# Neighbourhood mixer: each head's scores from its own 64 rows, the two heads into two PSUM banks

## Chip, cores and metric

The kernel runs on one core of a Trainium2 chip. The metric is the device time of one execution in microseconds (us). The kernel before takes 2350.06 us as the median of three runs (2348.45 to 2350.55).

## The reference, cut to what matters

A two-layer encoder trunk runs over two groups of tokens (512 and 256 tokens, 1024 wide) in float32. Layer 0 has two other attention mixers and a mixture of experts. Layer 1 has the neighbourhood attention that is changed here (mixer C), and a second mixture of experts. Tokens lie on a grid 64 wide; a query sees a window of 8 rows by 16 columns, with a learned bias.

```python
def mixer_c(u, rpb):                       # u: (B, S, 3 * 16 heads * 64)
    u = u.reshape(Bn, rows, GRID_W, 3, C_HEADS, HEAD_DIM)
    q, k, v = u[:, :, :, 0], u[:, :, :, 1], u[:, :, :, 2]
    ...
    def attend_row(r):
        ...
        s = jnp.einsum('bjqhd,bwjchd->bhjqwc', qr, kr).astype(jnp.float32) * scale
        ...
        s = jnp.where(mask, s + bias[None], NEG_INF)
        p = jax.nn.softmax(s.reshape(Bn, C_HEADS, n_cb, C_COL_BLOCK, wr * C_KEY_COLS), axis=-1).reshape(shp)
        o = jnp.einsum('bhjqwc,bwjchd->bjqhd', p.astype(v.dtype), vr)
```

The sum over `d` in the first einsum (the scores) has 64 terms for each head.

## The kernel before

The program has eight phases in a row, each ended by a barrier: first norm, mixers A and B, router, experts, **mixer C** (phase "c", from 1288 to 1651 us of the span), router, experts. Phase c works on 16 heads as 8 pairs of heads. `q` and `k` of a pair lie as 128 rows, 64 for each head, by 768 tokens (`TOK`). Four couples of two pairs (`par` 0 and 1) follow each other: three in a loop, the fourth written out; between couples the v projection of the next couple runs (`pe_v`, `v_blocks`).

A pair is ten units (`units_c`), each a block of queries against its near key tiles. Units 0 and 5 hold both heads, with 256 keys each. Units 1 and 2 are head 0 and head 1 of one block, with 384 keys, and so are units 3 and 4. Units 6 to 9 are the shorter group (64 queries, both heads) with 128, 192, 192 and 128 keys.

`TurnedAttention` runs the units as a software pipeline, where each engine has its order written out. At step j:

- The tensor engine (`pe`, L574) computes the scores of unit j (L583) into PSUM bank j % 2, the heads side by side in the columns. Then it runs a third of a projection block of the next pair (`during`, up to step 11: 9, 9 or 6 matmuls at L736), then the transposes of unit j-2 (L596), then, if unit j-3 closes a block, the products with v (L608). The products write head 0 to the output's partitions 0 to 63 and head 1 to 64 to 127, as matmuls of 128 rows by 64 columns.
- The vector engine (`dve`, L613) runs the pieces of `during` (at step 2 and, but in the last couple, at step 8 the low half of a weight split, L1511; in the second pair of a couple at step 5 that of v, L1521; at steps 6 and 12 copies of the next pair's q and k). Then it adds the bias and takes the maximum of unit j (L629, an instruction and a read of its accumulator for each head), which ends the use of the score bank and signals `negated`. It waits for the scores, and for the transposes of unit j-2, since the biased scores go into one of two buffers. Then come the reciprocal and scaling of unit j-1 (L638, L642, signal `scaled`), and the copy of a finished block (L648).
- The scalar engine (`act`) copies transposes out (L661), takes exponents (L669), and runs its own pieces of `during`.

A score matmul uses all 128 rows of the array. So that only one head counts, `q` is stored twice, `c(2, TOK)`: copy h holds head h in its own 64 rows and zeros in the other 64. `dve_early` writes the zeros at the start of phase c, and `split_heads` copies each half block of q out of PSUM as two instructions of 64 rows. A float32 matmul stands in the trace as two passes.

Of the kernel before, what the change touches and what calls it, by code (L numbers as in the profile page):

```python
# [30 lines left out]
HD = 64  # L31
# [35 lines left out]
def after(n):  # L67

    return n + 3
# [87 lines left out]
def program(nc, x_in, gains, w_a, w_qb, w_kvb, w_out, w_c, t5, onehot, rpb, router, w_gate, w_up, w_down,  # L157
            final_g, ident_in, col_mask, q_table, rope_in, token_numbers, y_out):
    es = ExitStack()
    with es:  # L160
# [381 lines left out]
        class TurnedAttention:  # L542
# [5 lines left out]

            def __init__(self, name, probs, pT, bias):
                self.name, self.bias = name, bias
                self.probs, self.pT = probs, pT
                self.scored = slots(f"{name}_scored")
                self.negated = slots(f"{name}_negated")
                self.exped = slots(f"{name}_exped")
                self.inverted = slots(f"{name}_den_inverted")
                self.scaled = slots(f"{name}_probs_scaled")
                self.turned = slots(f"{name}_turned_p")
                self.pT_in = slots(f"{name}_pT_in")  # L560
                self.summed = slots(f"{name}_summed")
                self.o_in = slots(f"{name}_o_in")
# [8 lines left out]
            def group_of(self, units, j):  # L571
                return sum(u.last for u in units[:j])

            def pe(self, pe, units, u0, g0, scores, v, beside=None, during={}):  # L574
                n = len(units)
                for j in range(n + 3):
                    if j < n:
                        u = units[j]
                        pe.wait_ge(self.negated if self.bias else self.exped, after(u0 + j - 2))
                        for i, h in enumerate(u.heads):  # L580
                            passes = scores(u, h)
                            for k, (q, keys) in enumerate(passes):
                                last = pe.matmul(score_ps[:u.nq, j % 2, u.cols(i)], q, keys, start=(k == 0), stop=(k == len(passes) - 1))  # L583
                        last.then_inc(self.scored, 1)
                    elif beside:
                        beside(j - n)
                    if j in during:
                        during[j]()
                    if 2 <= j <= n + 1:
                        u, b = units[j - 2], j % 2  # L590
                        pe.wait_ge(self.scaled, after(u0 + j - 2))
                        pe.wait_ge(self.pT_in, after(u0 + j - 4))
                        if u.kt < P:
                            settle(pe)
                        for i in range(len(u.heads) * len(u.tiles)):
                            last = pe.transpose(pT_ps[:u.kt, b, i * u.nq:(i + 1) * u.nq],  # L596
                                                self.probs[:u.nq, b, i * u.kt:(i + 1) * u.kt], ident[:u.nq, :u.nq])
                        last.then_inc(self.turned, 1)
                    if 3 <= j <= n + 2 and units[j - 3].last:
                        u, g = units[j - 3], g0 + self.group_of(units, j - 3)  # L600
                        pe.wait_ge(self.pT_in, after(u0 + j - 3))
                        pe.wait_ge(self.o_in, after(g - 2))
                        settle(pe)
                        heads = [(k, i, h) for k in self.group(units, j - 3) for i, h in enumerate(units[k].heads)]
                        for m, t in enumerate(u.tiles):
                            for k, i, h in heads:
                                at = (i * len(u.tiles) + m) * u.nq
                                last = pe.matmul(o_ps[h * HD:(h + 1) * HD, self.group_of(units, j - 3) % 2, :u.nq],  # L608
                                                 v(u, h, t), self.pT[:u.kt, k % 4, at:at + u.nq],
                                                 start=(m == 0), stop=(m == len(u.tiles) - 1))  # L610
                        last.then_inc(self.summed, 1)

            def dve(self, dve, units, u0, g0, bias, out, beside=None, during={}):  # L613
                n = len(units)
                for j in range(n + 4):
                    if j in during:
                        during[j]()
                    if j < n:
                        u, b = units[j], j % 2
                        dve.wait_ge(self.scored, after(u0 + j))  # L620
                        if self.bias:
                            dve.wait_ge(self.turned, after(u0 + j - 2))
                            settle(dve)
                            for i, h in enumerate(u.heads):
                                bb = bias(u, h)
                                s, o = score_ps[:u.nq, b, u.cols(i)], self.probs[:u.nq, b, u.cols(i)]
                                if len(bb.shape) == 3:
                                    s, o = (y.rearrange("p (b c) -> p b c", b=bb.shape[1]) for y in (s, o))
                                last = dve.tensor_tensor_reduce(o, s, bb, -1.0, HIGH, ALU.add, ALU.min, nmax[:u.nq, j, i:i + 1])  # L629
                            last.then_inc(self.negated, 1)  # L630
                        else:
                            dve.tensor_reduce(nmax[:u.nq, j, :len(u.heads)],
                                              score_ps[:u.nq, b, :u.nk * len(u.heads)].rearrange("p (h k) -> p h k", k=u.nk),
                                              AX.X, ALU.max, negate=True).then_inc(self.negated, 1)
# [112 lines left out]
        def copy_to(dst, src, scale=None):  # L747
            def copy(eng, bank):
                if eng.engine == mybir.EngineType.Activation:
                    return eng.activation(dst, src(bank), ACT.Copy, scale=1.0 if scale is None else scale)  # L750
                if scale is None:
                    return eng.tensor_copy(dst, src(bank))  # L752
                return eng.tensor_scalar(dst, src(bank), scale, None, ALU.mult)
            return copy

        def split_heads(q, scale):


            def copy(eng, bank):
                for h in range(2):  # L760
                    r = slice(h * HD, (h + 1) * HD)
                    last = copy_to(q(h)[r], lambda bank: bank[r, 0:HALF], scale)(eng, bank)
                return last
            return copy

        def cols(a, b, rows=P):
# [618 lines left out]
        class MixerC:  # L1385
# [4 lines left out]
            def __init__(self):  # L1390
                c = Carve()
                self.w = c(DC, 2 * P)
                more = Carve(ARENA - DC * D + 4 * 512)
                self.q = [c(2, TOK), more(2, TOK)]
                self.k = [c(TOK), more(TOK)]
                self.wv = more(DC, 2 * P)
                self.v = c(2 * NB, 2 * P)
# [2 lines left out]
                self.mask = c(7, CB)  # L1400
                c = Carve(C_PARTS_AT - 16 - DC * 2 * P)
                self.w1 = Carve(c.at)(DC, 2 * P)
                self.att = TurnedAttention("c", c(2, 512), Carve(ARENA - DC * D)(4, 512), bias=True)
                assert c.at <= C_PARTS_AT
                self.proj = Project("c")
                self.zeroed = sem("c_zeroed")
                self.units = units_c()
                self.tiles = 2 * NB
                self.windows_out = sem("c_windows_out")
# [28 lines left out]

            def copies(self, par):
                q, k = self.q[par], self.k[par]  # L1440
                out = [split_heads(lambda h, s=s: q[:, h, s:s + HALF], self.scale) for s in (0, HALF)]
                out += [copy_to(k[:, s:s + HALF], cols(0, HALF)) for s in (0, HALF)]
                return out

# [126 lines left out]
            def pe_pair(self, pe, c, par, last=False):  # L1571
# [4 lines left out]
                def piece(j):  # L1576
                    n, third = divmod(j, 3)

                    def next_qk():
                        if third == 0 and n % 2 == 0:  # L1580
# [5 lines left out]
                q, k = self.q[par], self.k[par]  # L1586
                v = lambda u, h, t: self.v[:u.kt, t, (2 * par + h) * HD:(2 * par + h + 1) * HD]
                self.att.pe(pe, self.units, len(self.units) * pair, self.tiles * pair,
                            lambda u, h: [(run_c(q[:, h], u.tile), run_c(k, u.tiles[0], len(u.tiles)))],
                            v, during={} if last else {j: piece(j) for j in range(12)})  # L1590

            def pe_v(self, pe, c):
# [23 lines left out]
                self.att.act(act, self.units, n * pair, self.tiles * pair, during={} if last and par else during)  # L1616

            def act(self, act):
                act.wait_ge(self.zeroed, 1)
                copies = self.copies(0) + self.v_copies()  # L1620
                for i in (0, 2):
                    self.proj.out_one(act, copies, 0, i)
# [6 lines left out]
                    self.proj.out(act, 0, copies, 6 * c + 6, first=4)  # L1629
                for par in range(2):  # L1630
                    self.act_pair(act, C_PAIRS // 2 - 1, par, last=True)

            def dve_early(self, dve):

                dve.memset(self.q[0], 0.0)
                dve.memset(self.q[1], 0.0).then_inc(self.zeroed, 1)

            def dve_pair(self, dve, c, par, last=False):
                n, h0, copies = len(self.units), 6 * c + (4 if par == 0 else 6), self.copies(1 - par)
# [10 lines left out]
                             lambda u: tokens_c(aT[:, pair], u.tile), during={} if last and par else during)  # L1650

            def dve(self, dve):
                dve.wait_ge(self.zeroed, 1)
                copies = self.copies(0) + self.v_copies()
                for i in (1, 3):
                    self.proj.out_one(dve, copies, 0, i)
# [859 lines left out]
        @block.vector  # L2516
        def _(dve):
            run(dve, {"mix0": [mix_a.dve_early, first_norm.dve], "a": [mix_a.dve], "b": [mix_b.dve], "mid0": [mids[0].dve],
                      "moe0": [experts.dve(0), tails[0].dve_first], "c": [tails[0].dve_lo_made, mix_c.dve_early, mix_c.dve],
                      "mid1": [mids[1].dve], "moe1": [experts.dve(1), tails[1].dve_last]})  # L2520

        @block.gpsimd
# [106 lines left out]
```

## Time and profile before

| what | value |
|---|---|
| median of 3 runs | 2350.06 us |
| the profiled execution: its time, its span | 2351.68 us, 2349.9 us |
| TensorE (PE) busy over the span | 2172.6 us (92%) |
| VectorE (DVE) busy | 1508.3 us (64%) |
| ScalarE (ACT) busy | 1293.0 us (55%) |
| phase c, from its first projection to the last copy | 1288.1 to 1650.6 us |

Times are us from the start of the span unless ns is written. PE is a matmul, PEld the load of its stationary operand. A matmul's row is longer than the distance to the next one's start, since matmuls are pipelined; distances between starts tell what one costs in a stream. In the timeline, "x4" says that four instructions of one line are merged, and a bracket gives the engine's idle time before the row and what ended it.

### The profile page before, as it was taken

How to read it: one execution, taken by the hardware profiler on the slowest of the kernel's cores; microseconds unless marked ns; L12 is line 12 of the kernel's file. 1: busy time of each engine (PE TensorE's matmuls, PEld its weight loads, DVE VectorE, ACT ScalarE, POOL GpSimd, SP SyncE). 2: the span in 40 equal slices, each digit the busy share in tenths (PEclk: the TensorE clock that was granted, in tenths of full speed). 3: DMA queues.
4: the chain of work that ended last, by engine and by line, in shares of the span. 5: the costliest groups of instructions: out<-in, count | busy, mean ns of one | idle time of the engine just before them, and what ended most of it. 6: DMA issues, size and time to landing. Idle time of an engine off the chain costs nothing. (4 is left out here: it accounts for less than half of the span.)

```text
span 2349.9 us, 32682 instructions
## 1 busy us (share of the span) xinstructions
PE 2172.6 (92%) x11688; PEld 1652.9 (70%) x11688; DVE 1508.3 (64%) x2073; ACT 1293.0 (55%) x1629; POOL 294.0 (13%) x242
## 2 busy tenths in 40 slices
PE   4998999998969999999996999999969999999997
PEld 3787886666846777777764988887756777777774
DVE  4223124556378898898885345444477889889886
ACT  4234143445246777777775334344436777767774
POOL 1000023000001122112203010010000221221210
PEclk9998998999979999999997999999979999999998
DMA  3301104000179999999982111111149999999993
GB/s 133 88 30 48 57 11 157 23 12 1 76 288 395 390 383 383 391 388 383 386 302 103 42 50 42 42 31 73 45 184 400 387 388 391 384 387 391 384 390 138
DMA packets 139604, 503.89 MB, mean 214 GB/s; under 512 B 14935, under 2 KB 23511, under 8 KB 136196
## 3 DMA queue, kind: packets, MB, share of 16 engines
q1 hardware_dynamic: 132292, 477.39, 52.8%
q0 software_dynamic: 6944, 24.38, 4.5%
q8 instruction: 50, 0.82, 0.1%
q10 hardware_dynamic: 288, 1.05, 0.1%
q14 instruction: 30, 0.25, 0.0%
HBM read 472.77 MB, written 31.52 MB: 215 GB/s over the span
## 5 line engine op out<-in xcount | busy, mean ns | idle before, releaser
L2051 DVE TENSOR_TENSOR w_lo<-arena,w_hi_more 128x2048 fp32r<-128x2048 f32 x192 | 431.3, 2286 | 121.5 <-ACT w_hi_more L2047 121.5
L2051 DVE TENSOR_TENSOR w_lo<-arena,w_hi 128x2048 fp32r<-128x2048 f32 x192 | 433.0, 2284 | 22.3 <-ACT w_hi L2047 19.7
L2047 ACT ACTIVATE w_hi<-arena 128x2048 fp32r<-128x2048 f32 x192 | 356.0, 1905 | 21.6 <-PE proj_ps L2065 12.6
L2047 ACT ACTIVATE w_hi_more<-arena 128x2048 fp32r<-128x2048 f32 x192 | 356.4, 1903 | 3.7 <-DMA arena<-w_up 3.3
L750 ACT ACTIVATE arena<-proj_ps 128x512 f32<-128x512 f32 (+6 forms) x78 | 40.1, 514 | 237.7 <-PE proj_ps L736 224.3
L2065 PE MATMUL proj_ps<-w_lo,x_hi 128*96 128x512 f32 x512 | 161.6, 397 | 0.0
L2065 PE MATMUL pT_ps<-w_lo,h_hi 128*96 128x512 f32 x512 | 161.1, 396 | 0.0
L2065 PE MATMUL score_ps<-w_lo,x_hi 128*96 128x512 f32 x512 | 159.7, 393 | 0.0
L661 ACT ACTIVATE arena<-pT_ps 128x512 f32<-128x512 f32 (+3 forms) x140 | 74.9, 535 | 146.1 <-PE pT_ps L596 145.5
L752 DVE COPY arena<-proj_ps 128x256 f32<-128x256 f32 (+6 forms) x44 | 22.5, 511 | 171.5 <-PE proj_ps L736 169.2
L2065 PE MATMUL proj_ps<-w_hi_more,x_lo 128*96 128x512 f32 x368 | 114.9, 393 | 0.0
L2065 PE MATMUL score_ps<-w_hi,x_lo 128*96 128x512 f32 x368 | 114.8, 393 | 0.0
L2065 PE MATMUL score_ps<-w_hi,x_hi 128*96 128x512 f32 x368 | 114.7, 392 | 0.0
L2065 PE MATMUL proj_ps<-w_hi_more,x_hi 128*96 128x512 f32 x368 | 114.6, 392 | 0.0
L2065 PEld LDWEIGHTS proj_ps<-w_lo,x_hi 128*96 128x96 f32 x512 | 83.9, 164 | 36.5 <-issue 0.3
L2065 PEld LDWEIGHTS pT_ps<-w_lo,h_hi 128*96 128x96 f32 x512 | 83.5, 163 | 36.3
L2065 PEld LDWEIGHTS score_ps<-w_lo,x_hi 128*96 128x96 f32 x512 | 82.6, 161 | 35.7
L2268 POOL COPY moe_scatter_idx<-idxT 96x1 uint32 (+1 forms) x30 | 5.5, 182 | 812.5 <-ACT arena L2144 812.5
L736 PE MATMUL proj_ps<-n_hi,c_qk_hi 128*128 128x384 f32 x256 | 102.2, 399 | 3.8 <-POOL n_lo L336 3.8
L583 PE MATMUL score_ps<-arena 128*128 128x256 f32 (+4 forms) x328 | 98.8, 410 | 7.1 <-DVE arena L752 4.8
L736 PE MATMUL proj_ps<-n_hi,a_hi 128*128 128x256 f32 (+1 forms) x288 | 99.5, 346 | 0.0
L736 PE MATMUL proj_ps<-n_lo,a_hi 128*128 128x256 f32 (+1 forms) x288 | 98.3, 341 | 0.0
(249 smaller groups left out, 4830.8 us busy)
## 6 DMA issues: line engine op xcount, KB each, us to landing
arena<-w_gate SPq DMA_DIRECT2D x128, 1024.0 KB, 8.5
arena<-w_up SPq DMA_DIRECT2D x128, 1024.0 KB, 8.2
arena<-w_down SPq DMA_DIRECT2D x128, 1024.0 KB, 6.7
aT<-w_a SPq DMA_DIRECT2D x12, 1024.0 KB, 4.9
arena<-w_c SPq DMA_DIRECT2D x12, 1024.0 KB, 4.8
arena<-w_out SPq DMA_DIRECT2D x2, 4096.0 KB, 16.3
residual_rows<-x SPq DMA_DIRECT2D x12, 512.0 KB, 2.6
arena<-residual_rows SPq DMA_DIRECT2D x6, 1024.0 KB, 7.3
```

What stands on the lines that cost most here:

```text
L583: last = pe.matmul(score_ps[:u.nq, j % 2, u.cols(i)], q, keys, start=(k == 0), stop=(k == len(passes) - 1))
L661: act.activation(self.pT[:u.kt, (j - 2) % 4, :w], pT_ps[:u.kt, b, :w], ACT.Copy).then_inc(self.pT_in, 1)
L736: last = pe.matmul(out(bank), a, b, start=(c == 0 and k == 0), stop=(c == n - 1 and k == 2))
L750: return eng.activation(dst, src(bank), ACT.Copy, scale=1.0 if scale is None else scale)
L752: return eng.tensor_copy(dst, src(bank))
L2047: act.activation(self.hi(run, i), self.raw[:, slot], ACT.Copy).then_inc(self.w_hi, 1)
L2051: dve.tensor_tensor(self.lo(run, i), self.raw[:, self.raw_slot(run, i)], self.hi(run, i).bitcast(F32), ALU.subtract).then_inc(self.w_lo, 1)
L2065: last = pe.matmul(bank[:CAP, half], a[:, c], w[:, j, half * 512:(half + 1) * 512], start=(c == 0 and n == 0), stop=(c == DC - 1 and n == 2))
L2268: pool.tensor_copy(self.scatter_idx[:CAP, :], idxT[:CAP, bass.ds(e, 1)]).then_inc(self.relisted, 1)
```

## The change

The scores of mixer C are computed from the 64 rows of a head alone: stationary and moving operand are rows 0 to 63 for head 0 and rows 64 to 127 for head 1. Head 0 writes bank 0 of the scores and head 1 bank 1, and the two heads' matmuls are issued one behind the other. Since a step fills both banks, it waits until the vector engine is done with the unit before (`negated` of unit j-1, where the kernel before waits for unit j-2). Units 1 and 2 are scored together at step 1, units 3 and 4 at step 3. The zeros, their semaphore and the split copies go: q is one array of 128 rows, copied by one instruction for each half. Mixer B uses the same class without the new flag.

```diff
+            def pe_scores_by_head(self, pe, units, u0, j, scores):
+
+                if units[j].heads[0]:
+                    return
+                pe.wait_ge(self.negated, after(u0 + j - 1))
+                settle(pe)
+                for u in units[j:j + 3 - len(units[j].heads)]:
+                    for h in u.heads:
+                        q, keys = scores(u, h)
+                        last = pe.matmul(score_ps[:u.nq, h, :u.nk], q, keys, start=True, stop=True)
+                    last.then_inc(self.scored, 1)
+
+            def scores_of(self, u, j, i):
+
+                return score_ps[:u.nq, u.heads[i], :u.nk] if self.by_head else score_ps[:u.nq, j % 2, u.cols(i)]
...
-                    if j < n:
+                    if j < n and self.by_head:
+                        self.pe_scores_by_head(pe, units, u0, j, scores)
+                    elif j < n:
...
-                                s, o = score_ps[:u.nq, b, u.cols(i)], self.probs[:u.nq, b, u.cols(i)]
+                                s, o = self.scores_of(u, j, i), self.probs[:u.nq, b, u.cols(i)]
...
-        def split_heads(q, scale):
-
-
-            def copy(eng, bank):
-                for h in range(2):
-                    r = slice(h * HD, (h + 1) * HD)
-                    last = copy_to(q(h)[r], lambda bank: bank[r, 0:HALF], scale)(eng, bank)
-                return last
-            return copy
...
-                self.q = [c(2, TOK), more(2, TOK)]
+                self.q = [c(TOK), more(TOK)]
...
-                out = [split_heads(lambda h, s=s: q[:, h, s:s + HALF], self.scale) for s in (0, HALF)]
+                out = [copy_to(q[:, s:s + HALF], cols(0, HALF), self.scale) for s in (0, HALF)]
...
-                            lambda u, h: [(run_c(q[:, h], u.tile), run_c(k, u.tiles[0], len(u.tiles)))],
+                            lambda u, h: (run_c(q[h * HD:(h + 1) * HD], u.tile), run_c(k[h * HD:(h + 1) * HD], u.tiles[0], len(u.tiles))),
...
-            def dve_early(self, dve):
-
-                dve.memset(self.q[0], 0.0)
-                dve.memset(self.q[1], 0.0).then_inc(self.zeroed, 1)
```

## Rows read from the trace of the kernel before

**Rows 1.** Busy time by stretch: start:end, length, each engine, granted clock, DMA.
```profile
1288.10:1325.15 37.05, 35.84 (x240) 35.67 (x241) 7.01 (x9) 5.06 (x8) 4.66 (x6) 0.95 0.19 68
...
1414.69:1449.40 34.71, 33.49 (x249) 28.38 (x249) 19.06 (x71) 16.78 (x47) 4.76 (x6) 1.00 0.09 31
1449.40:1485.48 36.08, 33.66 (x248) 28.32 (x248) 20.82 (x71) 18.47 (x48) 4.76 (x6) 1.00 0.21 68
...
1628.00:1650.60 22.60, 17.14 (x152) 11.32 (x152) 13.32 (x67) 13.52 (x42) 0.00 (x0) 0.99 0.38 163
```

**Rows 2.** Groups by shape in two pairs: count, busy us, mean ns, idle before.
```profile
L583 PE MATMUL score_ps<-arena 128*128 128x256 f32 x16 | 4.3, 392 | 1.6 <-DVE arena L752 1.6
...
L583 PE MATMUL score_ps<-arena 128*64 128x128 f32 x16 | 2.4, 273 | 0.0
```

**Rows 3.** Timeline of PE in the first pair of a couple.
```profile
1421.55 0.81 PE L583 MATMUL score_ps<-arena 128*128 128x384 f32 x2
...
1427.42 1.03 PE L583 MATMUL score_ps<-arena 128*128 128x256 f32 x4
...
1429.77 0.88 PE L608 MATMUL o_ps<-arena 128*64 128x128 f32 x12
1430.47 0.60 PE L583 MATMUL score_ps<-arena 128*64 128x128 f32 x4
...
1432.70 0.49 PE L596 MATMUL pT_ps<-ident,arena 128*128 128x128 f32 x3
1433.12 0.86 PE L583 MATMUL score_ps<-arena 128*64 128x192 f32 x4
...
1434.20 0.34 PE L736 MATMUL proj_ps<-n_lo,c_qk_hi 128*128 128x384 f32 x1
1434.37 0.34 PE L736 MATMUL proj_ps<-n_hi,c_qk_lo 128*128 128x384 f32 x1
...
1436.83 0.81 PE L583 MATMUL score_ps<-arena 128*64 128x192 f32 x4
...
1439.64 0.60 PE L583 MATMUL score_ps<-arena 128*64 128x128 f32 x4
```

**Rows 4.** Timeline of DVE in the same pair: the row that ends each unit's bias.
```profile
1422.38 0.08 DVE L629 DVE_READ_ACCUMULATOR2_ANT nmax<- 128x1 f32 x1
...
1430.71 0.08 DVE L629 DVE_READ_ACCUMULATOR2_ANT nmax<- 128x1 f32 x1
...
1433.80 0.08 DVE L629 DVE_READ_ACCUMULATOR2_ANT nmax<- 64x1 f32 x1
...
1436.92 0.07 DVE L629 DVE_READ_ACCUMULATOR2_ANT nmax<- 64x1 f32 x1
...
1440.69 0.08 DVE L629 DVE_READ_ACCUMULATOR2_ANT nmax<- 64x1 f32 x1
```

**Rows 5.** Timeline of the second pair of the couple, around step 6.
```profile
1465.20 0.60 PE L583 MATMUL score_ps<-arena 128*64 128x128 f32 x4
...
1468.53 0.08 DVE L629 DVE_READ_ACCUMULATOR2_ANT nmax<- 128x1 f32 x1
...
1469.20 0.55 PE L596 MATMUL pT_ps<-ident,arena 128*128 128x128 f32 x3 [1.61 <-DVE arena L642]
```

**Rows 6.** Timeline of the last pair: a score matmul that waits for DVE.
```profile
1629.98 0.08 DVE L629 DVE_READ_ACCUMULATOR2_ANT nmax<- 128x1 f32 x1
...
1630.12 0.91 PE L583 MATMUL score_ps<-arena 128*128 128x384 f32 x2 [0.38 <-DVE nmax L629]
```

**Rows 7.** Groups by shape in two pairs: copies of q and k.
```profile
L753 DVE TENSOR_SCALAR arena<-proj_ps 64x384 f32<-64x384 f32 x4 | 2.2, 552 | 0.0
...
L752 DVE COPY arena<-proj_ps 128x384 f32<-128x384 f32 x2 | 1.1, 548 | 0.0
```

**Rows 8.** Timeline of DVE at the start of phase c.
```profile
1290.13 1.34 DVE L1636 MEMSET arena<- 128x1536 f32 x1 [0.27 <-issue]
...
1298.53 1.12 DVE L753 TENSOR_SCALAR arena<-proj_ps 64x384 f32<-64x384 f32 x2 [7.07 <-PE proj_ps L736]
```

More of the change, by code:

```diff
@@ L542, in program, with __init__ @@
         class TurnedAttention:
-            def __init__(self, name, probs, pT, bias):
-                self.name, self.bias = name, bias
+            def __init__(self, name, probs, pT, bias, by_head=False):
+                self.name, self.bias, self.by_head = name, bias, by_head
                 self.probs, self.pT = probs, pT
@@ L1402, in __init__ @@
                 self.w1 = Carve(c.at)(DC, 2 * P)
-                self.att = TurnedAttention("c", c(2, 512), Carve(ARENA - DC * D)(4, 512), bias=True)
+                self.att = TurnedAttention("c", c(2, 512), Carve(ARENA - DC * D)(4, 512), bias=True, by_head=True)
                 assert c.at <= C_PARTS_AT
                 self.proj = Project("c")
-                self.zeroed = sem("c_zeroed")
                 self.units = units_c()
@@ L1618, in act @@
             def act(self, act):
-                act.wait_ge(self.zeroed, 1)
                 copies = self.copies(0) + self.v_copies()
@@ L1652, in dve @@
             def dve(self, dve):
-                dve.wait_ge(self.zeroed, 1)
                 copies = self.copies(0) + self.v_copies()
@@ L2518, in _ @@
             run(dve, {"mix0": [mix_a.dve_early, first_norm.dve], "a": [mix_a.dve], "b": [mix_b.dve], "mid0": [mids[0].dve],
-                      "moe0": [experts.dve(0), tails[0].dve_first], "c": [tails[0].dve_lo_made, mix_c.dve_early, mix_c.dve],
+                      "moe0": [experts.dve(0), tails[0].dve_first], "c": [tails[0].dve_lo_made, mix_c.dve],
                       "mid1": [mids[1].dve], "moe1": [experts.dve(1), tails[1].dve_last]})
```

## The prediction

> **What bounds the kernel now.** I read the busy times by stretch first. In the first pair of a couple PE is busy 33.49 of 34.71 us, in the second 33.66 of 36.08, while DVE has 19.06 and 20.82 and ACT less [rows 1]. So PE sets the length of these seven pairs, and any time that it saves or waits is time of the kernel. The last pair has no projections beside it: PE is busy 17.14 of 22.60 us there, and the chain through DVE and ACT decides.
>
> Second, the groups by shape, for what a score costs. A pass of 128 columns: four take 0.60 us with the tail of the last (0.273) in it, so (0.60 - 0.273) / 3 = 0.109 us from start to start. One of 256 columns: (1.03 - 0.392) / 3 = 0.213 [rows 2, 3]. It goes with the columns, about 0.85 ns each; 192 make 0.163 and 384 make 0.325. The reader should see that 64 stationary columns (the shorter group) cost as much as 128: only streamed columns count.
>
> Third, the timelines of PE and DVE in one pair, for the distance between the end of a unit's bias on DVE and the start of the next score on PE. Today PE is always ahead there, because it only waits for the unit before the last.
>
> **The change part by part.** *Score passes.* A pair has 4 head-units of 256 columns in this sense (2 units, 2 heads), 4 of 384, 4 of 128 and 4 of 192, two passes each: 8 x (0.213 + 0.325 + 0.109 + 0.163) = 6.5 us on PE. With two heads on separate halves of the rows, the passes may run side by side. No row of before has two halves of the rows at work. The nearest one has two halves of the columns: the products of L608, 12 passes of 128 columns in 0.88 us, (0.88 - 0.272) / 11 = 0.055 us each against 0.109 for the same width in a score [rows 3]. That is a full factor of two. Bounds: no overlap, 0 us; full, 3.25 us less per pair. I take full, because that row has the same float32 passes and the same order of heads.
>
> The Trainium skill, TensorE: Matmul & The Clock Gate, section "Measured speedup vs the span model", measured 3.07-fold for four row tiles where four would be ideal. By that share (an estimate) two heads would gain 1.54-fold, 2.3 us per pair in place of 3.25, and the sum below would be 7.6 us higher. The column row here shows no such loss, and I go by the row.
>
> *Changes of shape.* Where the shape of a matmul changes from 128 by 128 to another, the stream breaks. Three transposes, four score passes (128 by 64) and a projection start between 1432.70 and 1434.20 (second projection): 1.50 us. Without breaks they would take 3 x 0.109 + 4 x 0.163 + 0.17 = 1.15 [rows 3]. So in and out cost 0.35 us, 0.175 for each. Before, the scores of units 0 to 5 have the shape of their neighbours, and those of units 6, 8 and 9 follow products of their own shape. After, all stand alone: by the order of a step (score, projection, transposes, products) I count one more break at step 0, two each at steps 1, 3 and 5, and one each at steps 6, 8 and 9, ten in all (at steps 2 and 4 nothing is scored, at step 7 the count stays). 10 x 0.175 = 1.75 us per pair. Below: 0, if a change to row halves drains nothing; above: 3.5, if it costs twice as much. I take the measured one.
>
> *The new wait.* At step j PE waits for the bias of unit j-1, and everything behind it waits too: the projection third, the transposes of unit j-2 (for which ACT's copy waits) and the products. That bias itself waits for the transposes that PE issues near the end of step j-1, or for a weight split ahead of it on DVE. So the gap between score start and end of bias in the rows of before is the stall after [rows 3, 4]:
> step 3: 1422.46 - 1421.55 = 0.91 (bias of unit 2, behind the weight split);
> step 5: the same pattern, 0.91 (score row at 1427.42; the bias row is not shown twice);
> step 6: 1430.79 - 1430.47 = 0.32 (products cover the rest);
> step 7: 1433.88 - 1433.12 = 0.76;
> step 8: 1436.99 - 1436.83 = 0.16;
> step 9: 1440.77 - 1439.64 = 1.13 (behind the second weight split).
> At step 1 the 1.6 us of projection cover the bias of unit 0. Sum 4.19. From the signal to the matmul 0.06 us pass (1630.06 to 1630.12), the one case of before where a score waits for DVE [rows 6]; six times, 0.36. The two weight splits hang on ACT, not on PE, so PE's own saving ahead of steps 3 and 9 turns into more waiting there; I add 0.3. Together 4.85 us per pair. Bounds: nothing below 3.2, if the splits come 0.8 us earlier at both places; 6 above.
>
> First pair of a couple (four times): -3.25 + 1.75 + 4.85 = +3.35 us.
>
> Second pair (three times): the split of v puts the bias of unit 5 so late that it ends at 1468.61, when PE stood at 1465.20 with the next score. Already 0.97 late from step 5, PE now stops 3.41 + 0.06 - 0.97 = 2.5 us at step 6 instead of 0.38, and in return the transposes behind, which waited 1.61 us for the scaling, no longer wait [rows 5]. That adds 2.5 - 0.38 - 1.61 = 0.5: +3.85 us.
>
> Last pair: PE has room, but units 1 and 2 can be scored only after the bias of unit 0, and DVE has their bias ahead of the first scaling. In before that bias starts straight behind, at 1630.0 [rows 6]; after it waits for 0.06 + 0.75 of matmuls and about 0.4 of tail and signal. Of these 1.2 us some return in the gaps that follow; I take +1, between 0 and 3.
>
> *Copies and zeros.* Two copies of 64 rows on DVE cost 0.55 us each, one of 128 rows the same 0.55, so DVE saves 0.55 us per pair, ACT about as much [rows 7]. They stand at DVE's step 6 and ACT's step 3, where the engine then waits for PE's transposes or DVE's bias: nothing. The zeros (two of 1.34 us) run at the start of the phase in front of 7.07 us in which DVE waits for the first projection [rows 8]: nothing. No DMA is moved.
>
> Sum: 4 x 3.35 + 3 x 3.85 + 1 = 13.4 + 11.6 + 1 = +26 us. The terms hang together (a later PE finds more of its inputs ready), and I take off 2: +24. The profiled execution took 2351.68 us, 1.6 above the median; so 2351.7 + 24 = 2375.7 there, and 2350 + 24 = 2374 as a median.
>
> **The rivals.** A difference of 0.2% (4.7 us) is about what a measurement of this kernel can tell from none.
>
> *The row halves do not overlap.* Then the 3.25 us stay and eight pairs lose 26 us more, less what the last pair hides: about 2398. The column row speaks against it; that no row has two row halves speaks for it.
>
> *The waits are covered, and the kernel is faster.* If the bias of unit j-1 is done when PE comes to step j, a pair gets -3.25 + 1.75 = -1.5, seven pairs -10: 2340. It decides at a mean stall of 0.25 us over the six places (1.5 / 6). Four of the six rows show three times that and more, with no work in between that would grow; against it.
> The Trainium skill, TensorEngine Tiling (Array Packing), section "Theoretical Speedup", gives up to 2x for a contraction of 64 or less; taken alone, with neither breaks nor waits, that is 8 x 3.25 = 26 us: 2324. Its "Gotcha 1: PSUM Pressure" (row tiles need different banks) points the other way, to the lost second buffer. No row of before shows either.
>
> *The terms cancel.* With free breaks and 3.2 us of waiting, a pair loses nothing: 2345 to 2355.
>
> *The clock falls.* PE's idle time per pair grows from 1.2 to about 6 us. In the phase's first stretch, after an idle start, the mean granted clock is 0.95 over 37 us: 0.05 x 37 / 0.5 = 3.7 us at the lower of its two levels (1.2 of 2.4 GHz), 1.9 us lost [rows 1]. One such lapse in each of seven pairs would add 13 us: 2387, more if it lasts. The last pair, with PE busy 76%, still had 0.99, which speaks against it.
>
> **How the numbers follow.** Forecast 0.70; no overlap 0.09; clock 0.07; cancelled 0.06; faster 0.08. So slower 0.86, same 0.06, faster 0.08. The forecast's own range: free breaks (14 us less) down to 2360, breaks twice as dear up to 2388. The range of 2354 to 2400 leaves out the faster case, half of the cancelled one, and what lies beyond no overlap.
>
> **What would show it.** The pairs 34.7 and 36.1 us long become about 38 and 40, with the v projection between them unchanged. PE's waits list has scores waiting for DVE's maxima at steps 3, 5, 6, 7, 8 and 9, some 5 us per pair, where there were none; its transposes no longer wait 1.6 us for the scaling in second pairs. Score passes of the two heads start side by side, and the busy time of the score line falls by about half. If the pairs do not grow by the waits, the step of the new wait is wrong; if passes start one after the other, that of the overlap.

## The result, and the profile after

The changed kernel takes 2389.66 us (median of six executions, 2383.7 to 2398.7) where the kernel before, in turn with it on the same chip, takes 2350.31. The ratio is 1.0161, with a 95% interval of 1.0137 to 1.0185: slower by 1.6%, some 39 us. The profiled execution of the changed kernel took 2383.7 us, with a span of 2381.9; it is 32.0 us longer than that of before.

The page of the changed kernel gives the busy time of each engine. PE has 6 us less to do than before, and the kernel is longer all the same:

```profile
PE 2166.2 (91%) x11688; PEld 1634.1 (69%) x11688; DVE 1500.7 (63%) x2063; ACT 1289.1 (54%) x1621; POOL 294.0 (12%) x242
```

The windows of the changed kernel, with the columns of [rows 1]: a first pair, two second pairs, the last pair up to the first matmul of the output projection, and two short stretches in the middle of second pairs, around step 6:

```profile
1418.55:1456.76 38.21, 32.55 (x248) 25.71 (x249) 18.41 (x70) 16.29 (x46) 4.76 (x6) 1.00 0.09 29
...
1358.43:1399.76 41.33, 34.02 (x249) 27.02 (x249) 20.19 (x70) 18.01 (x47) 4.76 (x6) 0.96 0.18 60
...
1456.76:1499.23 42.47, 35.14 (x248) 27.88 (x249) 20.19 (x70) 18.01 (x47) 4.76 (x6) 0.92 0.18 58
...
1653.33:1683.60 30.27, 19.46 (x152) 11.44 (x153) 14.94 (x69) 16.63 (x45) 0.00 (x0) 0.70 0.29 124
...
1376.00:1385.00 9.00, 5.86 (x27) 4.97 (x28) 4.52 (x16) 2.47 (x9) 0.00 (x0) 0.81 0.32 117
...
1477.00:1486.00 9.00, 8.17 (x43) 6.93 (x41) 2.30 (x13) 2.47 (x10) 0.00 (x0) 0.62 0.32 115
```

The same stretch of the last pair, in the kernel before:

```profile
1628.00:1653.89 25.89, 17.14 (x153) 11.35 (x153) 14.86 (x69) 16.52 (x45) 0.00 (x0) 0.93 0.33 143
```

First pairs grew from 34.71 to 38.2 us at a full clock, with PE busy a little less than before (32.55 against 33.49 in [rows 1]): the growth is waiting. Second pairs grew from 36.1 to between 41.3 and 42.5, and there the clock is no longer full: two of them have 0.96 and one 0.92. The two short stretches hold lapses of the clock (stretches at its lower level) and so have 0.81 and 0.62 over 9 us. Both lapses came at the end of a long wait of PE at step 6, and the 8.17 of 9.00 us in the second are busy time of slowed matmuls behind it; the last section has the rows ahead of the falls. The last pair grew from 25.89 to 30.27, at a clock of 0.70 in place of 0.93.

PE's waits in the changed kernel, from 1320 us to the last pair (us in all, times, longest):

```profile
PE score_ps L583 <- DVE nmax L647: 35.1, 35, 2.5
...
PE score_ps L583 <- DVE arena L770: 5.3, 6, 1.3
...
PE pT_ps L614 <- DVE arena L660: 4.1, 7, 0.6
```

The first line is new: scores wait for DVE's maxima 35 times, 35.1 us, which is 5.0 us for each of seven pairs. The transposes wait 0.6 us at most, where second pairs had a wait of 1.61 before [rows 5].

The timeline of PE in the first pair of the changed kernel that starts at 1418.55:

```profile
1420.95 0.92 PE L583 MATMUL score_ps<-arena 64*128 64x384 f32 x4
...
1426.27 0.92 PE L583 MATMUL score_ps<-arena 64*128 64x384 f32 x4 [1.14 <-DVE nmax L647]
...
1432.86 0.70 PE L583 MATMUL score_ps<-arena 64*128 64x256 f32 x4 [0.89 <-DVE nmax L647]
...
1436.24 0.44 PE L583 MATMUL score_ps<-arena 64*64 64x128 f32 x4 [0.29 <-DVE nmax L647]
...
1439.61 0.54 PE L583 MATMUL score_ps<-arena 64*64 64x192 f32 x4 [0.83 <-DVE nmax L647]
...
1443.31 0.54 PE L583 MATMUL score_ps<-arena 64*64 64x192 f32 x4
...
1447.08 0.43 PE L583 MATMUL score_ps<-arena 64*64 64x128 f32 x4 [1.04 <-DVE nmax L647]
```

Two things are to be seen here. Four passes of 384 columns end after 0.92 us, where two took 0.81 [rows 3]: the two heads run side by side. And the waits at steps 3, 5, 6, 7 and 9 are 1.14, 0.89, 0.29, 0.83 and 1.04 us, 4.19 in all; step 8 shows none.

Two rows of DVE belong to the second of them, the ends of the biases ahead of steps 3 and 8:

```profile
1426.04 0.08 DVE L647 DVE_READ_ACCUMULATOR2_ANT nmax<- 128x1 f32 x1
...
1443.08 0.08 DVE L647 DVE_READ_ACCUMULATOR2_ANT nmax<- 64x1 f32 x1
```

The first ends at 1426.12, and the score that waited for it starts at 1426.27, 0.15 us later. The second ends at 1443.16, and the score of step 8 starts at 1443.31, again 0.15 us later. So step 8 waits as well; PE worked until 1443.16, and a pause of 0.15 us gets no bracket.

The whole difference of the two profiled executions, from the lengths of the pairs: four first pairs +13.35 us, three second pairs +16.8, the last pair +4.4, the v projections between them +0.3. Phase c so takes 400.6 us in place of 365.7, from its first projection to the output projection. The phases behind it take 2.3 us longer, and phase c began 5.2 us earlier; that start lay anywhere from 1282 to 1294 us in the profiles of this study and has nothing to do with the change. 13.35 + 16.8 + 4.4 + 0.3 + 2.3 - 5.2 = 32.0.

### The profile page after: what moved, and what is told of

It is laid out like the page before. It is cut to its first block and busy times, and to the rows that moved or that the text cites. A ratio compares the mean times of both kernels' runs of the same rounds, so it can differ in the third digit from the quotient of the medians.

```text
span 2381.9 us, 32721 instructions
## 1 busy us (share of the span) xinstructions
PE 2166.2 (91%) x11688; PEld 1634.1 (69%) x11688; DVE 1500.7 (63%) x2063; ACT 1289.1 (54%) x1621; POOL 294.0 (12%) x242
## 5 line engine op out<-in xcount | busy, mean ns | idle before, releaser
L768 ACT ACTIVATE arena<-proj_ps 128x512 f32<-128x512 f32 (+5 forms) x70 | 36.2, 518 | 238.7 <-PE proj_ps L754 224.0
L754 PE MATMUL proj_ps<-n_hi,c_qk_hi 128*128 128x384 f32 x256 | 96.7, 378 | 3.8 <-POOL n_lo L336 3.8
L687 ACT ACTIVATE arena<-arena,nmax 64x128 f32<-64x128 f32 (+3 forms) x128 | 62.6, 490 | 65.5 <-DVE nmax L647 63.3
```

The source lines that it names most:

```text
L687: last = act.activation(self.probs[:u.nq, b, u.cols(i)], src[:u.nq, b, u.cols(i)], ACT.Exp, scale=-1.0 if self.bias else 1.0, bias=nmax[:u ...
L754: last = pe.matmul(out(bank), a, b, start=(c == 0 and k == 0), stop=(c == n - 1 and k == 2))
```

## The experiments

Each experiment changes one part. First pairs are the clean place to read a mechanism, since their clock stays at 1.00 in every kernel; the windows below have the columns of [rows 1].

**The wait alone.** The changed kernel's order, banks and wait, but with the zero-doubled q on all 128 rows, so neither overlap nor changes of shape:

```diff
-                self.q = [c(TOK), more(TOK)]
+                self.q = [c(2, TOK), more(2, TOK)]
...
-                            lambda u, h: (run_c(q[h * HD:(h + 1) * HD], u.tile), run_c(k[h * HD:(h + 1) * HD], u.tiles[0], len(u.tiles))),
+                            lambda u, h: (run_c(q[:, h], u.tile), run_c(k, u.tiles[0], len(u.tiles))),
```

> The change's order, banks and wait, but with the zero-doubled q on all 128 rows, so no overlap of the heads and no row halves. Theory W (the wait for the bias of the unit before is the main cost): the waits of the changed kernel stay, about 4.5 us in a first pair, so first pairs take 34.7 + 4.2 to 4.8 = about 39 us, second pairs 36.1 + 5 = about 41, and the whole 2380 to 2390 us. Rival H (the matmuls on row halves cost, through breaks dearer than 0.175 us or through the clock): without row halves first pairs take 35 to 36 us and the whole 2352 to 2362. On the clock: if PE's idle time sets it, lapses remain, since the idle time per pair is the same as in the changed kernel; if the halved score work sets it, the granted clock is 1.00 in all pairs with projections.

Measured: 2396.05 us (2394.97 to 2397.41), 1.0192 of before [1.0175, 1.0209]. A first and a second pair:

```profile
1425.82:1465.51 39.69, 34.56 (x249) 28.36 (x249) 19.05 (x71) 16.77 (x47) 4.76 (x6) 1.00 0.09 28
...
1465.51:1509.29 43.78, 37.21 (x249) 30.44 (x249) 20.82 (x71) 18.58 (x48) 4.78 (x6) 0.92 0.17 56
```

The first pair is 39.69 - 34.71 = 4.98 us longer, with the clock at 1.00: that is the price of the wait. The wait alone makes the kernel slower than the whole change does, and slower than the 2380 to 2390 us that were expected; the row halves give some of it back. Two of the three second pairs ran at 0.92.

**The shape alone.** The kernel before with its banks and its wait, but with both heads' scores from rows 0 to 63. There is nothing to run side by side, and head 0's scores stand for both heads. Here units 1 to 4 are scored one by one, so 13 places change their shape instead of 10, by the prediction's way of counting:

```diff
-                            lambda u, h: [(run_c(q[:, h], u.tile), run_c(k, u.tiles[0], len(u.tiles)))],
+                            lambda u, h: [(run_c(q[0:HD, 0], u.tile), run_c(k[0:HD], u.tiles[0], len(u.tiles)))],
```

> The kernel before, with its banks and its wait, but the scores of both heads are taken from rows 0 to 63 (head 1 uses head 0's rows), so the passes stay one after the other and only the breaks between matmul shapes are added. Theory W, with 0.175 us a break: first pairs 34.7 + 1.75 = 36.5 us, the whole about 2350 + 14 = 2364, no score waits for DVE's maxima. Rival H: breaks of 0.35 us and more give first pairs of 38 us and 2378 or more. If breaks are free: 2350.

Measured: 2380.43 us (2380.28 to 2386.25), 1.0126 [1.0109, 1.0143]. A first, a second, the pair before the last, and the last pair:

```profile
1426.93:1464.15 37.22, 35.89 (x249) 27.74 (x249) 19.06 (x71) 16.78 (x47) 4.76 (x6) 1.00 0.08 29
...
1464.15:1503.57 39.42, 37.52 (x248) 28.93 (x249) 20.82 (x71) 18.47 (x48) 4.76 (x6) 0.96 0.19 62
...
1617.59:1654.49 36.90, 35.88 (x248) 27.73 (x249) 17.84 (x70) 15.83 (x46) 4.75 (x6) 1.00 0.05 15
...
1654.49:1689.00 34.51, 29.57 (x152) 18.13 (x153) 15.01 (x69) 16.50 (x45) 0.00 (x0) 0.53 0.25 107
```

The first pair is 2.5 us longer, and no score waits for a maximum in it: 2.5 / 13 = 0.19 us for each added change of shape on average, near the 0.175 of the prediction. The last pair was not expected: it ran almost wholly at the lower clock and took 8.6 us longer, though PE was busy 29.57 of 34.51 us, and 35.88 of 36.90 in the pair before it. That is a quarter of the 34.4 us by which this profiled execution is longer than that of before, and the changes of shape would be 2.5 us of the 8.6 at the price above. With it and the second pairs at 0.96, the kernel took 2380 us where 2364 had been expected.

**The wait taken away.** The changed kernel with a second set of two score banks, so that PE waits for the block before the last, as the kernel before did. The banks come from the transposes and the products, which keep one each:

```diff
+                self.score_banks = [[score_ps[:, 0], score_ps[:, 1]], [pT_ps[:, 1], o_ps[:, 1]]]
...
-                pe.wait_ge(self.negated, after(u0 + j - 1))
+                pe.wait_ge(self.negated, after(u0 + before - 1))
...
-                        last = pe.matmul(score_ps[:u.nq, h, :u.nk], q, keys, start=True, stop=True)
+                        last = pe.matmul(self.bank_of(units, u, h)[:u.nq, :u.nk], q, keys, start=True, stop=True)
...
-                        pe.wait_ge(self.pT_in, after(u0 + j - 4))
+                        pe.wait_ge(self.pT_in, after(u0 + j - (3 if self.by_head else 4)))
```

> The changed kernel with two sets of two score banks (the second set from the second transpose bank and the second output bank, so that transposes and products have one bank each), so that a step waits for the unit two score groups back, as before the change. Theory W: the stalls at steps 3, 5, 6, 7, 8 and 9 go, overlap and breaks stay: first pairs 34.7 - 3.25 + 1.75 = 33.2 us, second pairs about 34.6, the whole about 2340; the clock has no lapses beyond those of before. If the lapses come from the halved score work, not from idle time, they remain and the whole is about 2350. Rival H: first pairs near 38 us and 2375 or more. The single banks of transposes and products should cost under 0.3 us a pair, if ACT and DVE empty them within a step.

Measured: 2350.55 us (2345.83 to 2357.61, ten executions), 0.9998 [0.9986, 1.0009]. The pairs:

```profile
1407.27:1440.71 33.44, 32.12 (x248) 25.53 (x249) 18.29 (x70) 16.30 (x46) 4.76 (x6) 1.00 0.10 33
...
1353.30:1388.38 35.08, 32.26 (x248) 25.44 (x248) 20.54 (x71) 17.98 (x47) 4.77 (x6) 1.00 0.21 71
...
1440.71:1477.30 36.59, 33.77 (x248) 26.70 (x248) 20.54 (x71) 17.98 (x47) 4.76 (x6) 0.95 0.22 67
...
1617.84:1645.96 28.12, 18.48 (x153) 11.41 (x153) 15.15 (x69) 16.53 (x45) 0.00 (x0) 0.74 0.31 133
```

PE's waits in it no longer have a score that waits for a maximum. The largest is that of the transposes for the scaling, and the products now wait for the copy that empties their single bank:

```profile
PE pT_ps L627 <- DVE arena L673: 9.3, 10, 1.7
...
PE o_ps L639 <- DVE aT L679: 3.5, 7, 0.5
```

The kernel before has the first of them too, so it isn't a price of the bank that the transposes gave up:

```profile
PE pT_ps L596 <- DVE arena L642: 8.9, 10, 1.6
```

So the whole loss hangs on the wait: without it a first pair takes 33.44 us, 1.27 less than before. The two prices fit together: +4.98 for the wait and -1.27 for the rest make +3.7, and the changed kernel shows +3.5. Little of the gain in first pairs reaches the end: two of the three second pairs ran at 0.95 (36.6 us), and the last pair at 0.74 (28.12 us). Phase c is 2.6 us shorter than before in this profile (363.1 us), and the medians show no difference. Both lapses of second pairs came behind PE's wait of 1.7 us for the scaling at step 6, so the time of 2350 doesn't tell whether idle time or the halved score work went with them.

**The copies alone.** The kernel before with one copy of 128 rows for each half of q, and no zeros; its scores sum over both heads:

```diff
-                out = [split_heads(lambda h, s=s: q[:, h, s:s + HALF], self.scale) for s in (0, HALF)]
+                out = [copy_to(q[:, 0, s:s + HALF], cols(0, HALF), self.scale) for s in (0, HALF)]
...
-                dve.wait_ge(self.zeroed, 1)
```

> The kernel before with only the copies and the zeros changed: q is stored once, copied by one instruction of 128 rows, and no zeros are written; both heads' scores are taken over all 128 rows of that copy (so each is the sum of the two heads' scores). Theory W: the copies stand where DVE and ACT wait anyway, so the time is that of before, 2350 within 4 us, and phase c keeps 365.7 us within 1. Rival: the copies' 0.55 us on DVE at step 6 are on the path of second pairs (DVE goes from them straight to the bias of unit 6), so second pairs get 0.5 us shorter, the whole 2348. Clock: no lapses in pairs with projections.

Measured: 2351.26 us (2346.42 to 2353.37), 0.9993 [0.998, 1.0005]: no difference. A first and a second pair:

```profile
1413.35:1448.06 34.71, 33.48 (x248) 28.38 (x249) 18.52 (x70) 16.29 (x46) 4.76 (x6) 1.00 0.09 31
...
1358.65:1394.68 36.03, 33.62 (x249) 28.29 (x249) 20.27 (x70) 17.97 (x47) 4.76 (x6) 1.00 0.21 69
```

DVE does 0.54 us less than the 19.06 of [rows 1], as priced, and the pair keeps its 34.71 us to the hundredth. The second pair is not 0.5 us shorter either, as the rival had it: 36.03 against 36.08 [rows 1].

**The overlap taken away.** The changed kernel with both heads on rows 0 to 63, so that the passes follow each other (head 0's scores stand for both):

```diff
-                            lambda u, h: (run_c(q[h * HD:(h + 1) * HD], u.tile), run_c(k[h * HD:(h + 1) * HD], u.tiles[0], len(u.tiles))),
+                            lambda u, h: (run_c(q[0:HD], u.tile), run_c(k[0:HD], u.tiles[0], len(u.tiles))),
```

> The changed kernel, but both heads take rows 0 to 63 (head 1 uses head 0's rows), so that the two heads' passes can't run side by side; order, banks, wait and breaks stay. Theory W with full overlap in the changed kernel: the passes at steps 0, 1, 5, 6, 7 and 8 come back on PE's time; those ahead of steps 3 and 9, where the weight split sets the wait, are hidden: 2 to 3.2 us per pair more, first pairs 40.3 to 41.5 us, the whole 2400 to 2410. If overlap was worth nothing: as the changed kernel, 2384 to 2390. On the clock: PE is busier than in the changed kernel with the same waits, so the lapses in second pairs should become fewer if busy time sets them.

Measured: 2410.68 us (2409.8 to 2412.21), 1.0257 [1.024, 1.0274]. A first and a second pair, and the score at step 1 of the first:

```profile
1428.06:1468.68 40.62, 35.47 (x248) 27.88 (x249) 18.50 (x70) 16.29 (x46) 4.77 (x6) 1.00 0.08 27
...
1468.68:1514.78 46.10, 39.73 (x248) 31.25 (x248) 20.26 (x70) 18.09 (x47) 4.76 (x6) 0.89 0.16 53
...
1430.85 1.55 PE L583 MATMUL score_ps<-arena 64*128 64x384 f32 x4
```

The same four passes of 384 columns take 1.55 us on the same rows and 0.92 on separate ones. The overlap is worth 40.62 - 38.21 = 2.4 us of the pair: PE is busy 35.47 - 32.55 = 2.9 us longer, and 0.5 us of that falls into waits that the changed kernel has anyway (PE is without a matmul for 5.15 us of this pair, and for 5.66 in the changed kernel). What the expectation said of the clock did not come: PE is busier than in the changed kernel, and the lapses did not become fewer. This second pair has 0.89, where the same one of the changed kernel has 0.92.

**The idle time filled.** The changed kernel with useless matmuls on 128 rows issued ahead of the waiting scores, sized to the waits. The transposes keep one bank, and the other takes what the added matmuls write:

```diff
+                for n in range(fill.get(j, 0)):
+                    pe.matmul(pT_ps[:, 1, 0:HALF], n_hi[:, n % DC, 0:P], n_hi[:, n % DC, 0:HALF], start=True, stop=True)
...
+                            fill={3: 5, 5: 5, 6: 12 if par and not last else 0, 7: 4, 9: 5})
```

> The changed kernel with matmuls of no use (128 by 128, 384 columns, 0.17 us each) issued ahead of the waits: 5, 5, 4 and 5 at steps 3, 5, 7 and 9, and 12 at step 6 of second pairs; they write the second transpose bank, which is taken from the transposes. They are shorter than the waits that they fill, so they cost nothing by themselves. Theory L (part of the loss is the clock, which falls after PE's long waits): the lapses in second pairs and most of those of the last pair go, second pairs take 39.7 us in place of 41.3 to 42.5, the whole 2372 to 2378. Rival: the lapses come from the score passes on row halves, not from the waits; then they stay, and the time stays 2384 to 2390.

Measured: 2380.2 us (2379.27 to 2381.97), 1.0116 [1.0095, 1.0137]. A first, a second and the last pair:

```profile
1416.41:1454.68 38.27, 36.10 (x267) 28.79 (x268) 18.41 (x70) 16.30 (x46) 4.76 (x6) 1.00 0.08 29
...
1454.68:1494.55 39.87, 38.33 (x279) 30.81 (x279) 20.18 (x70) 18.02 (x47) 4.77 (x6) 1.00 0.19 61
...
1649.34:1679.20 29.86, 20.97 (x172) 13.55 (x172) 14.90 (x69) 16.69 (x45) 0.00 (x0) 0.82 0.29 125
```

First pairs stay at 38.27, so the added work fits into the waits. Two of the three second pairs now run at 1.00 and take 39.85 us, 3.75 more than before: that is about the mechanism's own price there, without the clock. Work that nobody needs made the kernel some 9 us faster than the changed one by the medians, and 4.5 us by the two profiled executions. The third second pair still took 41.39 at 0.96, and the whole lies between the two expectations, 2372 to 2378 and 2384 to 2390.

**Both.** Two sets of banks, with 10 useless matmuls at step 6 of second pairs and 4 at each step from 1 to 11 of the last pair:

```diff
+                    self.fill(pe, proj_ps[:, 0], fill.get(j, 0))
...
+                            fill={j: 4 for j in range(1, 12)} if last else {6: 10} if par and not isinstance(c, int) else {})
```

> The version with two sets of score banks, with useless matmuls (128 by 128, 384 columns) ahead of PE's remaining waits: 10 at step 6 of second pairs, where the transposes wait 2.3 us for the scaling, and 4 at each of steps 1 to 11 of the last pair. Theory L: the two lapses of 3.4 us in second pairs (1.5 us each) and the low clock of the last pair (0.74, 28.1 us to its end against 25.9 before) go, and phase c takes 356 to 359 us in place of 363.1; the whole about 2344, 6 below the kernel before. Rival: the clock in the last pair is not held by such matmuls, or they delay its chain by about what they give back; then as without them, 2350.

Measured: 2346.74 us (2344.66 to 2355.93, twelve executions), 0.9975 [0.9963, 0.9987]. A second and the last pair:

```profile
1446.25:1481.31 35.06, 33.97 (x258) 27.17 (x259) 20.51 (x71) 17.98 (x47) 4.75 (x6) 1.00 0.20 70
...
1621.89:1649.80 27.91, 23.17 (x197) 16.41 (x197) 15.05 (x69) 16.54 (x45) 0.00 (x0) 0.95 0.31 133
```

This version beats both kernels, by 0.25% against the one before, which is little more than these measurements can tell from none. Second pairs at a full clock take 35.06, 1.0 less than before; the third one still has a lapse, and phase c took 361.4 us where 356 to 359 had been expected. The last pair took 27.91 us at 0.95, with the added matmuls in it, and 28.12 at 0.74 in the run with two sets of banks alone. So either the clock decides little there, or the added matmuls cost the chain about what the clock gives back; this run can't tell them apart. The 2 us above the 25.89 of before remain, and what they are was not tested.

## Why the prediction was right, and where its sizes were off

*Direction and mechanism* were right: slower, by the wait for the unit before, which costs more than the row halves give back. The measured 2389.66 lies inside the range, 15.7 us above the forecast of 2374. Point by point:

- **The score passes.** Full overlap was taken and full overlap is what the runs show: four passes of 384 columns take 1.55 - 0.92 = 0.63 us less on separate rows than on the same ones, where 2 x 0.325 = 0.65 had been taken. The version with two sets of banks fits: with 10 breaks of 0.19, 1.9 us, the -1.27 of its first pair leaves -3.2 for the overlap, against -3.25 predicted. The Trainium skill, TensorE: Matmul & The Clock Gate, section "Measured speedup vs the span model", would have made it 2.3 by its share (an estimate), and that pair then -0.4 us; the measurement decides against it for two heads. The busy time of the score line fell by 3.18 us, near the 3.25, but by less than the half that was foretold, since it also counts the tail of each group's last pass. The windows of that line alone in the first pair, before:

```profile
1414.69:1449.40 34.71, 8.37 (x33) 4.60 (x33) 1.00 0.09 31
```

  and after:

```profile
1418.55:1456.76 38.21, 5.19 (x32) 2.19 (x33) 1.00 0.09 29
```

- **The changes of shape** cost 0.19 us each instead of 0.175, an average over 13 counted places.
- **The new wait.** 4.85 us were worked out, 4.98 measured by itself. Four of the brackets came within 0.1 us of the gap between score and bias of before (0.91, 0.32, 0.76, 1.13); step 3, behind the weight split, has 1.14 instead of 0.91, step 8 no bracket instead of 0.16, and from signal to matmul 0.15 us pass instead of 0.06. A bracket counts from the end of the matmul before, which lies behind the time at which the next could have started; from start to start the run with the wait alone shows all six. At step 7 of its first pair, for instance, the score starts 1.32 us after the transposes ahead of it, where 0.42 passed before [rows 3], 0.90 more:

```profile
1446.53 0.49 PE L614 MATMUL pT_ps<-ident,arena 128*128 128x128 f32 x3
...
1447.85 0.84 PE L583 MATMUL score_ps<-arena 128*64 128x192 f32 x4 [0.83 <-DVE nmax L647]
```

  Read in this way steps 3 and 5 to 9 are 1.06, 1.06, 0.47, 0.90, 0.31 and 0.94 us late, 4.74 in all.
- **First pairs** together: +3.35 predicted, +3.5 to +3.6 in three of them and +2.7 in the fourth.
- **Second pairs:** +3.85 predicted. At a full clock they cost +3.75, as the filled version shows; measured were 41.3, 42.5 and 41.3 us, +5.2 to +6.4. The difference is a part of the "clock falls" rival, which had been given a chance of 0.07 and a price of 13 us. It came true in three of seven pairs, with 16.8 - 3 x 3.75 = 5.5 us, beside the forecast and not in its place. The mistake was to treat the two as cases that exclude each other. What spoke against that rival, a last pair with PE busy 76% at 0.99, was a row of the old score passes and the old wait. And the 3.7 us from which its price was worked out were the end of a stretch at the lower level that had begun at 1271 us, before phase c.
- **The last pair:** +1 predicted, +4.4 measured. This is the step that failed. The prediction followed only the start, units 1 and 2, and let the delay shrink in the gaps behind, with no term for the clock. The timeline of the changed kernel shows it growing instead:

```profile
1653.33 0.70 PE L583 MATMUL score_ps<-arena 64*128 64x256 f32 x4 [0.32 <-DVE arena L770]
...
1658.12 1.11 PE L614 MATMUL pT_ps<-ident,arena 128*128 128x128 f32 x4 [1.50 <-DVE arena L660]
...
1659.89 0.08 DVE L647 DVE_READ_ACCUMULATOR2_ANT nmax<- 128x1 f32 x1
...
1660.12 1.65 PE L583 MATMUL score_ps<-arena 64*128 64x384 f32 x4 [0.89 <-DVE nmax L647]
...
1661.70 0.90 PE L614 MATMUL pT_ps<-ident,arena 128*128 128x128 f32 x3
```

  The same transposes before:

```profile
1632.10 0.66 PE L596 MATMUL pT_ps<-ident,arena 128*128 128x128 f32 x4 [1.07 <-DVE arena L642]
...
1634.09 0.55 PE L596 MATMUL pT_ps<-ident,arena 128*128 128x128 f32 x3 [0.68 <-DVE arena L642]
```

  The first transposes come 4.79 us after the pair's first score instead of 4.10, the second 8.37 instead of 6.09: the second stand behind the score of step 3, which waits for the bias of unit 2, and here no projection fills the time. Four passes of 384 columns take 1.65 us there instead of 0.92, at the lower clock. How the 4.4 us divide between the wait and the clock was not separated. With the waits filled and the clock at 0.82, 4.0 stay; without the wait, at 0.95, 2.0 stay. The run with the wait alone sets a lower bound for the wait and the new order of units 1 and 2. Its last scores start 20.62 us after the pair's first, at a clock of 0.92, where 16.94 us passed before at 1.00:

```profile
1669.13:1689.75 20.62, 15.06 (x93) 9.24 (x93) 10.25 (x51) 10.54 (x32) 0.00 (x0) 0.92 0.42 181
```

  The 0.92 is one lapse of 3.4 us, which at half speed costs 1.7 us at most; so of these 3.7 us at least 2.0 are not the clock.
- **Copies and zeros:** nothing was predicted, and no difference was measured.
- **The 2 us taken off** because the terms hang together came from no row, and nothing like them is seen: the pairs grew by 13.35 + 16.8 + 4.4 = 34.6 us where 26 had been added up. That the profiled execution lies only 8 us above its forecast is in part luck: phase c began 5.2 us earlier in it, which has nothing to do with the change.
- **Behind the pairs** nothing was predicted. The phases after phase c lost 2.3 us in the profiled execution. The median of the executions lies 6 us above the profiled one. One other has 0.958 and the same time; the four longer ones (2389.4 to 2398.7 us) have mean granted clocks of 0.949 to 0.954, against 0.959 in the profiled one: the time went with the clock. The filled version, with 0.960 and more in each execution, spread over 2.7 us only. Which stretches lose it in executions that left no profile is not known.

The Trainium skill, TensorEngine Tiling (Array Packing), section "Gotcha 1: PSUM Pressure", says that row tiles write to different PSUM banks. No run here put two row halves into one bank, so the need isn't shown by this case. The runs show what following it cost: 5 us a pair for the buffer that the second head took, against 3.2 us of overlap.

## What to carry to other kernels

Here two row halves ran side by side with a bank for each, and the stream took half the time; before you give a second bank to such a pair, count what that bank did. Here it was the second buffer of the scores, and handing PE a wait for the unit just before cost more than the overlap gave, and the gaps between the start of a score and the end of a bias in the old trace foretold that wait within a quarter of a microsecond at each step. Add the clock to such a sum as a term and not as a separate case: look at the granted clock of each stage after, and if it fell, try useless matmuls in the new gaps before judging the idea.

## What the runs showed of the hardware

The granted clock fell behind long waits of PE in some runs, and without one in another. In the second pairs of the changed kernel each fall came at the end of the wait at step 6: PE was busy 0.59 of the 3.0 us ahead of the one at 1378.9, and 1.25 and 0.71 ahead of the other two. In the run with the shape alone the falls of second pairs came near the start of the pair, with PE busy 2.24 of the 3.0 us. The kernel before has fewer, 1.39, at the end of its wait at step 6, and kept the full clock. The rows, in this order:

```profile
1375.90:1378.90 3.00, 0.59 (x5) 0.45 (x6) 2.96 (x9) 0.70 (x3) 0.00 (x0) 1.00 0.12 16
...
1462.33:1465.33 3.00, 2.24 (x28) 1.59 (x26) 0.90 (x3) 0.38 (x1) 0.30 (x1) 1.00 0.24 51
...
1466.50:1469.50 3.00, 1.39 (x10) 1.07 (x8) 2.96 (x9) 0.85 (x3) 0.00 (x0) 1.00 0.32 41
```

In the run with the shape alone, each of the three second pairs held one lapse of 3.4 us at the lower level. Two microseconds into the last pair the clock fell again and stayed at the lower level for 37.5 us in a row, past the end of the pair:

```profile
1656.50:1694.00 37.50, 32.82 (x158) 20.86 (x159) 19.26 (x68) 21.50 (x47) 0.00 (x0) 0.50 0.20 85
```

PE was busy 32.82 us of them, but a matmul at this level is busy for longer (1.65 us instead of 0.92 for four passes), so that share can't be compared with one at the full clock. The kernel before had PE idle for a quarter of the last pair's 22.60 us and kept 0.99 [rows 1]. The two differ only in the rows of the score matmuls, 64 instead of 128, and the changes of shape that come with them. Idle time alone, on which the prediction argued about the clock, is therefore not what goes with it. It is not 64 rows alone either: with 128-row scores and the new wait, two second pairs had 0.92. What it is stays open.

With useless matmuls on 128 rows the lapses became fewer. All three second pairs of the changed kernel have one, and with the matmuls one pair of three; with two sets of banks two have one, and with the matmuls one. The last pair got 0.82 instead of 0.70, and 0.95 instead of 0.74. The lapse that stayed stands 0.8 us behind the start of the third second pair in both runs (at 1552.4 and 1534.4 us), not at the waits that were filled; why there, no run tells.
